# Experts: the sample's tokens held and the weights streamed in three rounded passes, the prompt in four column tiles

### What is the reference?

```
def expert_choice_ffn(h, w_router, w_gate, w_up, w_down):
    ...
    C = EC_CAPACITY * N // N_EXPERTS        # 128 for the sample, 32 for the prompt
    gate, idx = lax.top_k(aff.T, C)
    xe = tok[idx]                           # 16 experts x C x 1024
    hid = jax.nn.silu(jnp.einsum("ecd,edf->ecf", xe, w_gate)) * jnp.einsum("ecd,edf->ecf", xe, w_up)
    ye = jnp.einsum("ecf,efd->ecd", hid, w_down) * gate[..., None].astype(tok.dtype)
    out = jnp.zeros_like(tok).at[idx.reshape(-1)].add(ye.reshape(-1, D))
```

### What does the change do?

The 128 sample tokens of an expert are now the held operand, split into a high and a low part (`xh`, `xl`); the weights are split on ScalarE (high) and VectorE (low) as they arrive, in twelve units of half a 512-column block, and stream past the tokens in three passes. Results have tokens on the partitions, so the hidden layer is turned before the last product, and the last product needs no turn. The 32 prompt tokens use the unsplit weights in plain fp32: four products of 256 columns go to four groups of 32 output columns. The buffers of a pair of weight blocks are freed together, after the prompt's product with them. The two halves of `w_ple_gate` go through the same split ring.

```
+WE = 512
...
+class ExpertRing:
+    UNITS = 2
+    SLOTS = 2
+
+    def __init__(self, core, mem):
+        sb = lambda name, shape, dt=F32: mem.enter_context(core.nc.sbuf_tensor(name, shape, dt))
+        self.hi, self.lo = (sb("e_" + half, [P, self.SLOTS, KT, WE], F32R) for half in ("hi", "lo"))
+        self.mid = [sb("e_raw2", [P, KT, WE]), sb("e_raw3", [P, KT, WE])]
+        self.pair = sb("e_raw4", [P, 2, KT, WE])
...
+    def ks(self, u):
+        return slice((u % self.UNITS) * KT // self.UNITS, (u % self.UNITS + 1) * KT // self.UNITS)
...
 def stage_experts
...
-            for j in range(RING):
-                load(0, j)
-            with sp.Fori(1, E) as e:
-                for j in range(RING):
-                    sp.wait_ge(used[j], e)
-                    load(e, j)
...
+            for e in range(1, E):
+                for b in range(BLOCKS):
+                    if b % 2 == 0:
+                        sp.wait_ge(S[("pg", "pu", "pd")[b // 2]], e)
+                    load(e, b)
...
-            def product(bank, slot, cols, src, before=lambda k: None):
                 for k in range(KT):
-                    before(k)
-                    last = pe.matmul(ps[:, bank, 0:CAP], raw[slot][:, k, cols], src[:, k, :], start=(k == 0), stop=(k == KT - 1))
...
+            def unit(e, u):
+                b, n = u // 2, (u // 2) % 2
+                bank = (G_BANK, U_BANK, Y_BANK)[b // 2] + n
+                src = (xh, xl) if b < 4 else (hth, htl)
+                hi, lo = ring.halves(e * UNITS + u)
+                pe.wait_ge(S["lo"], e * UNITS + u + 1)
...
+                ks = range(KT)[ring.ks(u)]
+                for k in ks:
+                    last = split3(pe, ps[:, bank, :], [a[:, k, :] for a in src], (hi[:, k, :], lo[:, k, :]), k == 0, k == KT - 1)
+                last.then_inc(S["unit"], 1)
+
+            def prompt(e, slots, src, done):
+                for k in range(KT):
+                    for j in range(GROUP):
+                        at = (j % 2) * QW
+                        last = pe.matmul(ps[j * CAP_P:(j + 1) * CAP_P, P_BANK, 0:QW], src(k), raw[slots[j // 2]][:, k, at:at + QW],
+                                         start=(k == 0), stop=(k == KT - 1), skip_group_check=True)
+                last.then_inc(S[done], 1)
...
+            for e in range(E):
+                for u in range(4):
+                    unit(e, u)
+                if e:
+                    pe.wait_ge(S["y_p"], e)
+                gate_or_up(e, (0, 1), "pg")
+                for u in range(4, 8):
+                    unit(e, u)
+                turn_hidden(e, 0)
+                pe.wait_ge(S["gated_p"], e + 1)
+                gate_or_up(e, (2, 3), "pu")
+                turn_hidden(e, 1)
+                for u in (8, 9):
+                    unit(e, u)
+                turn_hidden_prompt(e)
+                for u in (10, 11):
+                    unit(e, u)
+                if e + 1 < E:
+                    if group(e + 1)[1] == 0:
+                        turn_group(group(e + 1)[0])
+                    turn(e + 1)
+                pe.wait_ge(S["hpt"], e + 1)
+                prompt(e, (4, 5), lambda k: hpt[:, k % 2, (k // 2) * CAP_P:(k // 2 + 1) * CAP_P], "pd")
...
+            def high(w):
+                hi, _ = ring.halves(w)
+                ks, b = ring.ks(w), (w // ring.UNITS) % BLOCKS
+                act.wait_ge(loaded[b], 16 * (w // UNITS) + 16)
+                if w >= AHEAD:
+                    act.wait_ge(S["unit"], w - AHEAD + 1)
+                act.activation(hi[:, ks, :], raw[b][:, ks, :], ACT.Copy).then_inc(S["hi"], 1)
...
+            def low(w):
+                hi, lo = ring.halves(w)
+                ks, b = ring.ks(w), (w // ring.UNITS) % BLOCKS
+                dve.wait_ge(S["hi"], w + 1)
+                dve.tensor_tensor(lo[:, ks, :], raw[b][:, ks, :], hi[:, ks, :].bitcast(F32), ALU.subtract).then_inc(S["lo"], 1)
```

More of the change, by code:

```diff
@@ L1848, in rest @@
         dve.tensor_copy(self.idx_group[:, :], ps[:, 4, 0:E // GROUP])
[L1849 to L1853, removed]
+        dve.tensor_copy(self.idx_s[:, :], ps[:, 0, 0:E]).then_inc(self.done, 1)
+        for j in range(GROUP):
+            part = slice(j * CAP_P, (j + 1) * CAP_P)
+            dve.tensor_scalar(self.idx_quarters[part, :], ps[part, 1, 0:E], float(GROUP), float(j), ALU.mult, ALU.add)
+        dve.tensor_copy(self.gate_s[:, :], ps[:, 2, 0:E])
+        dve.tensor_copy(self.gate_quarters[:, :], ps[:, 3, 0:E]).then_inc(self.done, 1)
+        dve.wait_ge(self.done, 2)
     def tensor(self, pe):
@@ L1861, in tensor, with place, halves, __init__ @@
                       start=True, stop=True, skip_group_check=True)
-        pe.transpose(ps[0:CAP_P, 1, 0:E], self.posf[:, CAP_S:CAP], i16)
         pe.transpose(ps[:, 2, 0:E], self.val[:, 0:CAP_S], i16)
-        pe.transpose(ps[0:CAP_P, 3, 0:E], self.val[:, CAP_S:CAP], i16).then_inc(self.tr_done, 1)
+        for j in range(GROUP):
+            part = slice(j * CAP_P, (j + 1) * CAP_P)
+            pe.matmul(ps[part, 1, 0:E], self.posf[:, CAP_S:CAP], i16, start=True, stop=True, skip_group_check=True)
+            last = pe.matmul(ps[part, 3, 0:E], self.val[:, CAP_S:CAP], i16, start=True, stop=True, skip_group_check=True)
+        last.then_inc(self.tr_done, 1)
+class ExpertRing:
[6 more added lines that the diff above has]
+        self.pair = sb("e_raw4", [P, 2, KT, WE])
+    def place(self, core, mem):
+        sb = lambda name: mem.enter_context(core.nc.sbuf_tensor(name, [P, KT, WE], F32))
+        self.raw = [sb("e_raw0"), sb("e_raw1")] + self.mid + [self.pair[:, 0], self.pair[:, 1]]
+    def ks(self, u):
+        return slice((u % self.UNITS) * KT // self.UNITS, (u % self.UNITS + 1) * KT // self.UNITS)
+    def halves(self, u):
+        b = u // self.UNITS
+        return self.hi[:, b % self.SLOTS], self.lo[:, b % self.SLOTS]
 class PleProduct:
     EARLY = 5
-    def __init__(self, core, mem):
-        sb = lambda name, shape: mem.enter_context(core.nc.sbuf_tensor(name, shape, F32))
+    def __init__(self, core, ring):
         self.core = core
[L1879 to L1882, removed]
+        flat = [b[:, :, :].rearrange("p k c -> p (k c)") for b in ring.mid]
         self.kt = PLE // P
@@ L1919, in keep, with stage_experts @@
                            ).then_inc(self.read, 1)
-def stage_experts(core, top, spare, x_place, w_ahead, ahead, w_mem):
+def stage_experts(core, top, spare, x_place, ring, ahead):
     nc, io = core.nc, core.io
[L1924 to L1927, removed]
+    UNITS = 12
+    BLOCKS = UNITS // ring.UNITS
+    AHEAD = ring.UNITS * ring.SLOTS
     HALF = KT // 2
-    groups = ((0, CAP_S, 0), (1, CAP_P, CAP_S))
-    w_ahead.place(core, w_mem, "w_ple_gate")
+    QW = D // GROUP
     with core.stage_memory() as mem:
@@ L1933, in stage_experts @@
         top.place_results(core, mem)
-        idx, gate = top.idx, top.gate
-        raw = [sb(f"e_raw{n}", [P, KT, WE]) for n in range(2)] + ahead.ring
+        ring.place(core, mem)
+        raw = ring.raw
         rows = [x_place[:, n * HALF:(n + 1) * HALF, :].rearrange("p k c -> p (k c)") for n in range(2)]
[L1937 to L1941, removed]
@@ L1948, in stage_experts @@
[L1948 to L1952, removed]
-        ps = core.ps
-        X_BANK, Y_BANK, QUARTER = 6, 7, D // 4
-        half = lambda n: slice(n * HALF, (n + 1) * HALF)
-        LAST, GROUPS = E - 1, E // GROUP
@@ L1959, in per @@
[L1959 to L1969, removed]
-        block = mem.enter_context(nc.Block())
[L1972 to L1997, removed]
@@ L1999, in skip @@
-        def skip(*_):
-            pass
+        xh, xl = sb("e_xh", [P, KT, P], F32R), sb("e_xl", [P, KT, P], F32R)
+        flat = core.raw[:, :, :].rearrange("p k c -> p (k c)")
+        xp = flat[:, 0:D].rearrange("p (k c) -> p k c", c=P)
+        hth, htl = sb("e_hth", [P, KT, P], F32R), sb("e_htl", [P, KT, P], F32R)
+        hpt = sb("e_hpt", [P, 2, P])
+        ys, yp = flat[:, D:2 * D], sb("e_y_p", [P, QW])
+        at_get = [sb("e_at_get_s", [P, 1], U32), sb("e_at_get_p", [P, 1], U32)]
@@ new lines, in stage_experts @@
+        at_put = [sb("e_at_put_s", [P, 1], U32), sb("e_at_put_p", [P, 1], U32)]
+        hid = spare[:, 0:2 * WE].rearrange("p (n c) -> p n c", n=2)
+        hid_p = spare[:, 2 * WE:2 * WE + QW]
+        loaded = core.sems("e_w_loaded", BLOCKS)
+        names = ("hi lo unit pg pu pd sig gated hid sig_p gated_p hid_p ht_tr ht_hi ht_lo hpt_tr hpt x_tr x_hi x_lo xp_tr xp "
+                 "y_s y_p get_ready group_ready put_ready")
+        S = {n: core.sem("e_s_" + n) for n in names.split()}
+        S["rows_in"], S["prompt_in"], S["added"] = core.kept_sems("e_s_dma", 3)
@@ L2002, in _ @@
+        ps = core.ps
+        G_BANK, U_BANK, Y_BANK, P_BANK, T_BANK = 0, 2, 4, 6, 7
+        x_rows = core.x_res.rearrange("t (j c) -> (t j) c", j=GROUP)
+        group = lambda e: (e // GROUP, e % GROUP)
+        in_half = lambda n: slice(n * HALF, (n + 1) * HALF)
```

(324 more changed lines are left out.)

58 lines of the change are left out of this document (9 added, 49 removed).

### Where does the old version spend its time?

How to read it: one execution, slowest core, us unless ns; L and a number is a source line. 1 busy time by engine, 2 the same in 40 slices (tenths; PEclk the granted TensorE clock), 3 DMA queues, 4 the chain that set the end, 5 groups by cost and what they waited for, 6 DMA issues and landing times. The chain is left out here.

```text
span 2384.9 us, 33937 instructions
## 1 busy us (share of the span) xinstructions
PE 2177.9 (91%) x14162; PEld 1923.8 (81%) x14162; DVE 909.8 (38%) x1730; ACT 666.9 (28%) x1198; POOL 179.8 (8%) x258
## 2 busy tenths in 40 slices
PE   5995997999999999689995799999999999999998
PEld 5995873555677778578884799999999999999586
DVE  4202653444277596544657111111111111111365
ACT  3311213555243443444331111111111111111465
POOL 0112110000000000010000000001100000000000
PEclk9997997999999999899997899999999999999999
DMA  3212310111312322643222777777776777677221
GB/s 133 107 65 86 111 68 22 23 23 23 116 52 98 99 71 71 205 148 113 101 88 109 267 260 252 261 246 251 252 251 237 256 261 250 232 252 241 57 84 67
DMA packets 195827, 352.22 MB, mean 148 GB/s; under 512 B 21440, under 2 KB 72768, under 8 KB 194272
## 3 DMA queue, kind: packets, MB, share of 16 engines
q1 hardware_dynamic: 177296, 286.24, 35.2%
q0 software_dynamic: 18384, 63.84, 8.2%
HBM read 295.57 MB, written 54.44 MB: 147 GB/s over the span
## 5 line engine op out<-in xcount | busy, mean ns | idle before, releaser
L2076 PE MATMUL ps<-e_x,e_raw 128*128 128x160 f32 x4096 | 561.0, 300 | 0.0
L2076 PEld LDWEIGHTS ps<-e_x,e_raw 128*128 128x128 f32 x4096 | 558.7, 191 | 0.4
L2076 PE MATMUL ps<-e_h,e_raw 128*128 128x160 f32 x2048 | 296.7, 299 | 0.0
L2076 PEld LDWEIGHTS ps<-e_h,e_raw 128*128 128x128 f32 x2048 | 281.6, 190 | 0.9
L2181 ACT ACTIVATE aff_hidden<-ps 128x160 f32<-128x160 f32 x128 | 38.8, 303 | 495.7 <-PE ps L2076 495.7
L2201 DVE TENSOR_TENSOR aff_hidden<-ps,aff_hidden 128x160 f32<-128x160 f32 x128 | 41.5, 324 | 288.7 <-ACT aff_hidden L2181 288.7
L158 PE MATMUL ps<-act_hi,w_hi 128*128 128x512 f32 (+1 forms) x384 | 144.6, 377 | 6.1 <-DVE w_lo L308 4.3
L868 PE MATMUL ps<-a_p,v_ones 128*128 128x512 f32 (+1 forms) x288 | 140.3, 569 | 0.0
L159 PE MATMUL ps<-act_lo,w_hi 128*128 128x512 f32 (+1 forms) x384 | 138.8, 362 | 0.0
L160 PE MATMUL ps<-act_hi,w_lo 128*128 128x512 f32 (+1 forms) x384 | 138.5, 361 | 0.0
L2209 DVE TENSOR_SCALAR e_y_s<-ps,gate_s 128x256 f32<-128x256 f32 x64 | 30.9, 483 | 272.5 <-PE ps L2126 272.5
(11 more groups left out here) (294 smaller groups left out, 3731.1 us busy)
## 6 DMA issues: line engine op xcount, KB each, us to landing
e_raw<-in_w_gate_e SPq DMA_DIRECT2D x32, 2048.0 KB, 7.9
e_raw<-in_w_up_e SPq DMA_DIRECT2D x32, 2048.0 KB, 11.8
e_raw<-in_w_down_e SPq DMA_DIRECT2D x32, 2048.0 KB, 8.3
w_raw<-in_w_blk SPq DMA_DIRECT2D x10, 1024.0 KB, 4.9
w_raw<-fm_scratch SPq DMA_DIRECT2D x80, 128.0 KB, 2.4
w_raw<-in_w_blk SPq DMA_DIRECT2D x16, 512.0 KB, 5.2
fm_scratch<-gate_out POOLq DMA_DIRECT2D x32, 256.0 KB, 2.3
tm_scratch<-m_x POOLq DMA_DIRECT2D x50, 128.0 KB, 2.0
```

The lines of the kernel that those rows point to most:

```text
L2076: last = pe.matmul(ps[:, bank, 0:CAP], raw[slot][:, k, cols], src[:, k, :], start=(k == 0), stop=(k == KT - 1))
```

### What were the times without the change?

| | |
|---|---|
| time, median of 3 runs (us) | 2385.9 (2385.85 to 2388.51) |
| span of the profiled execution (us) | 2384.9 |
| PE busy | 2177.9 us, 91% |
| PE weight loads (PEld) busy | 1923.8 us, 81% |
| DVE (VectorE) busy | 909.8 us, 38% |
| ACT (ScalarE) busy | 666.9 us, 28% |
| HBM read, written | 295.57 MB, 54.44 MB |

### What was predicted before the run?

TensorE was taken to bound the expert stage: sample 32.7, prompt 10.5, turns 2.8, plus 2 us of handovers and late weights, 48 us per expert against 55.8. Saving 125 us gave 2262 us, range 2222 to 2350.

### Faster or slower?

New time over old: 0.950, so faster.

The changed kernel takes 2265.7 us (median of 4 runs, 2263.44 to 2269.07) against 2385.9 us before: a ratio of 0.950, 95% interval 0.9485 to 0.9512, or 120 us less. The profiled execution spans 2261.6 us, 123.3 us less than the one before.

What follows compares the result with a forecast made beforehand.

Steps and rivals of the forecast that it cites:

- TensorE bounds the stage before and after: Expert stage: TensorE, busy 106.65 of 107 us at full granted clock, sets the time; transfers take a share of 0.72.
- The sample takes 144 passes of 0.227 us, 32.7 us: Sample tokens, per expert: 144 rounded products of 512 columns, at the last stage's pace of three per 0.68 us.
- The prompt takes 10.5 us, since four column tiles overlap: Prompt tokens, per expert: 96 fp32 products of 256 columns, 41.8 us one after another, 10.5 us four-wide.
- the 109 ns reckoned for one record alone: GLA stage: a 128-column record by scaling; 34 ns each was seen, so tiles were taken to overlap about threefold.
- Turns 2.8 us, handovers and late weights 2 us: Per expert: about 20 turns, plus an allowance for handovers between ScalarE/VectorE rounding and TensorE and for late weights.
- 48 us: Forecast time of one expert after the change: a sum of 46.0 us plus 2 us added.
- The stage before took 892.4 us: Expert products before the change, read as 1331.4 to 2223.8 us: 55.8 us per expert.
- the saving of 7.8 us per expert: Expert stage: forecast gain per expert, by 16 experts 125 us, all on the path.
- Transfers rise to about 285 GB/s, a share of 0.84, and nearly keep pace: Expert stage: traffic up from 245 GB/s, with little slack since buffers are freed in pairs.
- The way to the other side: no overlap of tiles 2760 us, twofold 2425 us: Prompt products: without overlap 41.8 us, expert 79 us; twofold 20.9 us, expert 58 us; chance of slower overall 0.19.
- The scaled record of 218 ns: Prompt products: one fp32 record of 256 columns, scaled from 136 ns at 160 columns.
- "one after another": Prompt products without tile overlap: 192 records in sequence, 41.8 us per expert.

### Why was the prediction right?

The main cause, shown by taking it away: the sample's products went from plain fp32 to three rounded passes. With the sample put back to plain fp32 and all the rest as changed, the kernel took 2386.5 us, 1.0003 times (0.9989 to 1.0017) the time before. So the new order of work, by itself, was worth nothing; the rounded passes carry all of the 120 us. They do so only with the prompt's four column tiles working at once: with the same products one tile after another the kernel took 2634.0 us, longer than before.

Counting columns says why. Before, an expert streamed 192 products of 160 columns. A plain fp32 product of 512 columns shows as two records of 0.435 us (13.91 us for 32), each nearly as long as two rounded passes of 0.233 us, so it counts as four passes: 122,880 columns. After the change with a plain sample it is 48 x 512 x 4, and for the prompt 96 x 256 x 4 over four tiles that work at once: again 122,880. With three passes it is 98,304, a fifth less. The Trainium skill, "FP8 and Floating Point Precision", section "TensorE Precision Notes", gives true fp32 four passes through the array; by that rule a split in three saves one pass of four, and these runs agree: 0.870 us for a plain product of 512 columns, 0.700 us for three rounded passes. The time fell by less than a fifth, from 55.4 to 47.6 us per expert, a seventh. Of the missing 3.3 us, 2.8 us are the pace: a rounded pass of 512 columns takes 0.233 us and half a plain fp32 record 0.217 us, at which the 144 passes would take 31.3 us in place of 34.1. Turns and waits are not the reason; they shrank from about 3.2 to 2.7 us.

Step by step:

- *TensorE bounds the stage before and after.* Right. It is busy 106.65 of 107 us before and 99% after, at full granted clock, and every change of its work in the experiments moved the time.
- *The sample takes 144 passes of 0.227 us, 32.7 us.* The mechanism was right, the pace a little short. The passes run at 0.233 us here, and the 144 with their starts take 34.1 us (about 11.4 for the gate, 11.3 for the up and 11.4 for the down products).
- *The prompt takes 10.5 us, since four column tiles overlap.* Right: three products of 3.6 us, 10.8 us. The prediction read threefold overlap from 64x64 tiles in the GLA stage and still reckoned with fourfold. The row was misread, which did no harm: its 1.10 us hold the 0.27 us that the last record lasts, and two cuts of the same row (below) show four records per 0.11 us, as long as the 109 ns reckoned for one record alone. That four tiles of 32 columns, each streaming its own columns over the same 128 rows, overlap as fully was an inference, and it held: four records start within one record's 0.216 us. The Trainium skill, "TensorEngine Tiling (Array Packing)", section "Performance Considerations", gives four column tiles for 32 held columns; the 56 ns per record, about a quarter of 216 ns, agree with it.
- *Turns 2.8 us, handovers and late weights 2 us.* Together 4.8 us; what remains in the trace beside the passes and the prompt is 47.6 - 34.1 - 10.8 = 2.7 us. This excess of 2.1 us covered the shortfalls of 1.4 us for the sample and 0.3 us for the prompt, so that 48 us came out against 47.6 us measured. That they offset each other was luck.
- *The stage before took 892.4 us.* Misread. The row taken as its end was the second part of a merged row, cut at the edge of the view; the stage took 886.8 us, 55.4 us per expert, of which about 3.2 us and not 3.6 are turns. Both periods, before and after, were about 0.4 us too long for unrelated reasons, and so the saving of 7.8 us per expert came out the same as measured: luck again.
- *Transfers rise to about 285 GB/s, a share of 0.84, and nearly keep pace.* Right: 292 to 300 GB/s, 0.85 to 0.87. With one of the sample's three passes left out the kernel took 2129.1 us: the transfers fill up (a share of 1.02 to 1.03 at 349 to 362 GB/s), and an expert fell by 8.5 us and not by the 11.2 us that TensorE was spared. So about 8.5 us of room were left under the change.
- *The way to the other side: no overlap of tiles 2760 us, twofold 2425 us.* The right thing to fear, priced too high. With the same products in the order tile by tile the kernel took 2634.0 us, with two tiles at a time 2380.1 us. The scaled record of 218 ns held: within one tile a record takes 216 ns. What failed is "one after another": even tile by tile, neighbouring tiles overlap where one ends and the next begins, 0.8 us at each of three changes, so a record takes 179 ns on average. Twofold overlap would have been a draw, not a loss.

The GLA row of the kernel before, cut at two places (start, us, engine, line, operation, out<-in, count):

```profile
762.29 0.83 PE L1197 MATMUL ps<-g_v,g_diff 64*64 64x128 f32 x24
762.40 0.72 PE L1197 MATMUL ps<-g_v,g_diff 64*64 64x128 f32 x20
```

### What carries over to other kernels?

Where TensorE is the bound, count the columns that it streams, times passes, over the tiles that work at once; here two plain-fp32 kernels with the same count, but quite another order of work, took the same time within the interval. Splitting an fp32 operand in two and making three products pays when the engines that do the splitting are idle: here VectorE and ScalarE took on 394 and 343 us of work, and all that shows of it on TensorE is a wait of 0.57 us at the head of 12 of the 16 experts, 6.9 us. When a narrow operand is packed into column tiles, put products of different tiles next to each other in program order; the same products with the two loops exchanged took 368 us more.

### What did the runs show of the hardware?

- Column tiles overlap by order: 64 plain fp32 records of 256 columns take 3.6 us with four tiles in turn, 6.2 us with two, 11.4 us with one at a time, where one quarter, one half and the whole of 13.9 us had been reckoned. Within one tile the records start 0.216 us apart. The difference lies at the changes of tile, where seven or eight records show in 0.4 us in place of three or four.
- A rounded pass of 512 columns has a pace of 0.227 us in the last stage and of 0.233 us in the expert stage, both at full granted clock. The work of VectorE and ScalarE is not what slows it: in the tile-by-tile kernel three passes take 0.70 us in a microsecond in which both do nothing. The transfers are not it either: in the changed kernel three passes take 0.70 us in a microsecond without any. The cause stays open.

The passes and the microsecond around them, first in the tile-by-tile kernel, then in the changed one (rows of the timeline; rows by stretch with PE, PEld, DVE, ACT, POOL busy, PEclk, DMA share, GB/s):

```profile
1714.04 0.40 PE L159 MATMUL ps<-e_hi,e_xh 128*128 128x512 f32 x1
...
1714.74 0.40 PE L159 MATMUL ps<-e_hi,e_xh 128*128 128x512 f32 x1
...
1714.00:1715.00 1.00, 1.00 (x6) 0.77 (x5) 0.00 (x0) 0.00 (x0) 0.00 (x0) 1.00 0.55 193
```

```profile
1344.20 0.39 PE L159 MATMUL ps<-e_hi,e_xh 128*128 128x512 f32 x1
...
1344.90 0.39 PE L159 MATMUL ps<-e_hi,e_xh 128*128 128x512 f32 x1
...
1344.00:1345.00 1.00, 1.00 (x6) 0.82 (x5) 1.00 (x1) 0.99 (x2) 0.00 (x0) 1.00 0.00 0
```

- With the stage bound by transfers, the weight loads and indirect row transfers together moved 344 to 362 GB/s in five stretches of 100 us. The Trainium skill, "DMA: Bandwidth & Descriptors", section "Specifications", gives about 358 GB/s from HBM for one core. The mean comes near it, but these runs do not show it as a limit: weight loads alone moved 396 GB/s over 5 us of the tile-by-tile kernel, at a share of 1.05:

```profile
1716.00:1721.00 5.00, 5.00 (x23) 4.04 (x22) 2.84 (x2) 3.53 (x2) 0.00 (x0) 1.00 1.05 396
```
